# Moving three sets of matmul operands to other byte offsets in SBUF in a two-layer encoder kernel

## The edit

Three constants move operands in SBUF. `A_PHASE` is the byte offset, modulo 2048, at which the shared region `base` starts; it goes from 0 to 64, and so `ahi` and `alo` lie at offset 64 (each of their 22 blocks is 2048 bytes). `C_PAD` puts 192 bytes ahead of `xchi`, which then lies, with `xclo`, at offset 64 + 192 = 256; the tensors behind it and those that share its place move along. `O_PHASE` goes from 0 to 192, the offset of `ohi` and `olo`. The weights (`W_PHASE`) and `xhi`, `xlo` (`X_PHASE`) stay at 0. No instruction is added, removed or reordered.

```diff
-LINE, W_PHASE, X_PHASE, A_PHASE, O_PHASE = 2048, 0, 0, 0, 0
+LINE, W_PHASE, X_PHASE, A_PHASE, O_PHASE = 2048, 0, 0, 64, 192
+C_PAD = 192
...
         o, out = start, []
         for name, shape, dt in items:
+            if name == "xchi":
+                o += C_PAD
             if name == "ohi":
                 o += (O_PHASE - o) % LINE
             out.append(at(name, shape, o, dt))
...
     v_at = m1_at + 3 * 8192
-    xc_at = v_at + 8192
+    xc_at = v_at + 8192 + C_PAD
     sigo_at = xc_at + 2 * 8192
```

## The computation

```python
def conv_gated_mlp(xn, w_up, conv_w, conv_b, w_down):        # D_FF = 2816
    gate, val = jnp.split(xn @ w_up, 2, axis=-1)
    return (jax.nn.silu(causal_dwconv(gate, conv_w, conv_b)) * val) @ w_down
...
    xc = jax.nn.silu(causal_dwconv(xm, ml_conv_w, ml_conv_b)).reshape(bsz, seq, ML_HEADS, ML_HEAD_DIM)
    q = jnp.einsum('bshd,hde->bshe', xc, ml_w_q)
    k = jnp.einsum('bshd,hde->bshe', xc, ml_w_k)
...
    o = jnp.einsum('bckgqj,bcjkd->bcqkgd', p.astype(vb.dtype), vb).reshape(bsz, seq, nq)
    return o @ w_o
...
    for layer in range(DEPTH):                                # DEPTH = 2
        xn = rmsnorm(h, norm_mix_g[layer])
        mix = s5_mlstm_mixer(xn, ...) if layer % 2 == 0 else swa_sink_attention(xn, ...)
        h = h + mix
        h = h + conv_gated_mlp(rmsnorm(h, norm_ffn_g[layer]), ...)
    return rmsnorm(h, norm_final_g)
```

## Where the time went without the edit

| what | value |
|---|---|
| median of 3 runs | 1069.69 us (1069.47 to 1070.51) |
| the profiled execution's own time | 1070.5 us |
| its span in the profile | 1068.7 us |
| TensorE busy (PE) | 1058.3 us, 99% of the span |
| weight loads (PEld) | 866.8 us, 81% |
| VectorE (DVE), ScalarE (ACT), GpSimd (POOL) | 632.3, 464.6, 186.3 us |
| share of the chain that ended last | PE 93%, VectorE 3% |
| granted TensorE clock, mean | 0.998 of full speed |

### One profiled run, no edit

One profiled execution on the slowest core, in us unless ns is written; L12 is line 12 of the kernel. 1 busy time (PEld: TensorE's weight loads), 2 busy tenths in 40 slices (PEclk: granted clock), 3 DMA queues, 4 the chain that ended last, 5 costly groups with the idle time before them and its releaser, 6 DMA issues.

```text
span 1068.7 us, 15530 instructions
## 1 busy us (share of the span) xinstructions
PE 1058.3 (99%) x5552; PEld 866.8 (81%) x5552; DVE 632.3 (59%) x876; ACT 464.6 (43%) x733; POOL 186.3 (17%) x245
## 2 busy tenths in 40 slices
PE   9999999999999999999999999999999999999997
PEld 8787778888888888888888777888888888888886
DVE  6798755567666666633334774756666666643332
ACT  5455664544344444422323665554444444422221
POOL 8998911300000000000000221310000000000000
PEclk9999999999999999999999999999999999999999
DMA  6551025133222222323224111322222222222322
GB/s 231 168 128 40 15 91 197 59 119 118 94 89 92 98 98 98 98 99 118 98 102 144 61 60 41 118 94 100 85 99 93 98 98 98 98 99 99 119 79 79
DMA packets 36459, 107.27 MB, mean 100 GB/s; under 512 B 7808, under 2 KB 10112, under 8 KB 36160
## 3 DMA queue, kind: packets, MB, share of 16 engines
q1 hardware_dynamic: 36416, 106.69, 29.2%
HBM read 102.09 MB, written 3.15 MB: 98 GB/s over the span
## 4 chain that ended last, share of the span: by engine, by line
PE 93%; DVE 3%; ACT 1%; DMA 1%; SPq 1%; issue 1%; POOL 0%; DVEq 0%; ACTq 0%
PE bank L1596 29%; PE bank L1597 29%; PE bank L1598 29%; PE bank L1620 2%; DMA raw<-wstream 1%; PE bank L1986 1%; PE bank L1963 1%; PE bank L1743 1%; PE bank L1808 1%; DVE ssum L1090 0%; SPq L360 0%; PE bank L1707 0%; DVE wlo L1057 0%; DVE gtmp L1109 0%; PE bank L1687 0%
## 5 line engine op out<-in xcount | busy, mean ns | idle before, releaser
L1596 PE MATMUL bank<-xhi,whi 128*128 128x512 f32 x960 | 376.1, 392 | 0.8 <-DVE wlo L1057 0.6
L1597 PE MATMUL bank<-xlo,whi 128*128 128x512 f32 x960 | 373.7, 389 | 0.0
L1598 PE MATMUL bank<-xhi,wlo 128*128 128x512 f32 x960 | 373.6, 389 | 0.0
L1057 DVE TENSOR_TENSOR wlo<-raw,whi 128x1024 fp32r<-128x1024 f32 x177 | 226.0, 1278 | 205.4 <-ACT whi L702 204.8
L702 ACT ACTIVATE whi<-raw 128x1024 fp32r<-128x1024 f32 x177 | 187.1, 1058 | 323.2 <-PE bank L1598 301.0
L1596 PEld LDWEIGHTS bank<-xhi,whi 128*128 128x128 f32 x960 | 180.2, 188 | 40.6 <-DVE wlo L1057 1.0
L1598 PEld LDWEIGHTS bank<-xhi,wlo 128*128 128x128 f32 x960 | 180.2, 188 | 37.4
L1597 PEld LDWEIGHTS bank<-xlo,whi 128*128 128x128 f32 x960 | 180.3, 188 | 37.0 <-issue 0.2
L1596 PE MATMUL bank<-ahi,whi 128*128 128x512 f32 (+1 forms) x374 | 141.0, 377 | 0.0
L1598 PE MATMUL bank<-ahi,wlo 128*128 128x512 f32 (+1 forms) x374 | 140.8, 377 | 0.0
L1597 PE MATMUL bank<-alo,whi 128*128 128x512 f32 (+1 forms) x374 | 140.8, 377 | 0.0
(11 more groups left out here) (264 smaller groups left out, 1052.1 us busy)
## 6 DMA issues: line engine op xcount, KB each, us to landing
raw<-wstream SPq DMA_DIRECT2D x177, 512.0 KB, 3.2
xin<-xT SPq DMA_DIRECT2D x8, 256.0 KB, 6.3
raw<-wstream SPq DMA_DIRECT2D x8, 256.0 KB, 5.6
h<-xT SPq DMA_DIRECT2D x1, 2048.0 KB, 8.4
u_scratch<-uperm SPq DMA_DIRECT2D x1, 1024.0 KB, 5.5
uc<-u_scratch SPq DMA_DIRECT2D x8, 128.0 KB, 4.5
bandsb<-band SPq DMA_DIRECT2D x1, 1024.0 KB, 4.8
outT<-outb SPq DMA_DIRECT2D x2, 512.0 KB, 2.8
```

The lines of the kernel that those rows point to most:

```text
L1057: V.tensor_tensor(wlo[:, t % RING, :], raw[:, t % RAWS, :], whi[:, t % RING, :].bitcast(f32), ALU.subtract).then_inc(lo_done, 1)
L1596: MM(dst, wh, rhi, start=start, stop=False)
L1597: MM(dst, wh, rlo, start=False, stop=False)
L1598: return MM(dst, wl, rhi, start=False, stop=stop)
```

## Timing with the edit

About level: a run takes 0.28% more time than it did.

| | us |
|---|---|
| before, median of 8 runs | 1069.72 (1069.43 to 1070.51) |
| after, median of 8 runs | 1073.06 (1072.36 to 1073.71) |
| ratio after to before | 1.0028, 95% interval 1.0019 to 1.0037 |
| span of the profiled execution, before and after | 1068.7 and 1071.3 |

What follows compares the result with a forecast made beforehand. TensorE, busy 99% of the span, was taken to bound the kernel, so only the distance between 1338 matmuls could change. A saving of 0 to 1.3 us gave 1069.0 us, range 1060 to 1074.

Steps and rivals of the forecast that it cites:

- fixed part: In each TensorE matmul reading moved operands: about 12 ns of the start-to-start distance that do not depend on the columns.
- The likeliest case: On the moved operands' matmuls: the column-independent time stays or loses a nanosecond at most, 0 to 1.3 us, so 1069.0 us.
- leaned to faster: Whole kernel: 0.38 faster by over 0.2%, 0.38 within 0.2%, 0.24 slower, since some column-independent time could be lost.
- the slow side: Moved operands' matmuls: reads do not meet at offset 0; the shift adds 3 ns x 1338 = 4 us, 1073.7 us; slower 0.24.
- 1338 matmuls: TensorE matmuls reading moved operands: down projections 3 x 330 and 3 x 44, attention's output 3 x 64, q/k 3 x 8.

## Looking back

### Why the prediction missed

The cause of the 3.3 us: TensorE's 512-column matmuls start later after one another when the moving operand does not lie at the weights' offset modulo 256 bytes. Before, all lay at 0 and a matmul started every 226.7 ns. With the down projections' operands 64 bytes behind the weights it is 228.9 ns, with the attention's output operands 192 behind it is 233.3 ns: 990 x 2.2 ns + 192 x 6.7 ns = 3.5 us, less 0.3 us that the 132 matmuls of 256 columns gained. Moving the weights and all operands to 64 together gave 1069.86 us, the time of before; moving the weights alone by 192 bytes slowed the 512-column matmuls of every product to 233.3 ns and the kernel to 1095.19 us. So at 512 columns it is the difference that counts, not where an operand or the weights lie.

Point by point:

- The prediction said that TensorE bounds the kernel and that the change can act only through the distance between matmuls. That was right: no wait stands ahead of the matmuls whose operands moved, and their longer distances add up to 3.2 of the 3.3 us.
- It took a fixed part out of every matmul's distance, a part that does not depend on the columns, and said: "The likeliest case is that the fixed part stays, or loses a nanosecond". This was the step that failed. The prediction put 1069.0 us, a hair faster, with 0.24 for slower. The fixed part (226.7 ns less twice the 106.7 ns that 256 columns take, some 13 ns) was there at equal offsets too and went below that in no 512-column row; unequal offsets added 2.2 or 6.7 ns to it. The 12 ns of the prediction came from seven and nine distances, read as 225.7 and 118.9 ns, too few for the rounding of a start; 226.7 and 120.0 over 70 distances and more change nothing in the argument.
- It leaned to faster because there is a fixed part, so there is something to lose. That does not follow: the trace showed one offset for all operands, so it could not say whether that is the good or the bad one. Something was lost in one place only, the 256-column matmuls, and their 132 x 2.2 ns are less than a tenth of what the others cost.
- For the slow side it supposed that at offset 0 two reads do not meet and that the shift adds a quarter of the fixed part. The sign was right; that reads meet is not shown. Its price, 3 ns on all 1338 matmuls or 4 us, came near the 3.3 us by luck, as a mean of unlike terms: 2.2 ns at 64, 6.7 ns at 192, nothing at 256, and a gain at 256 columns.
- It gave all three shifts one rate. 64, 192 and 256 bytes have different prices, and the attention's operands, with 192 of the 1338 matmuls but the worst offset, carried over a third of the loss.

What stays open: which two reads meet, if it is reads that meet. The weight load of the following matmul runs beside each matmul, and the dependence on the difference of the two offsets points to it, but no run took the load away. The weight blocks' own offsets (0, 512, 1024 and 1536 in a tile) make no difference: before the change all 176 `ahi` matmuls with `whi` of the first down projection last 389 ns. That 256 behaves as 0 rests on the 24 q/k matmuls, and only 0, 64, 128, 192 and 256 were measured. At 256 columns the rate is not explained: with the weights alone moved it was 117.7 and then 113.5 ns at one and the same offset.

### What to carry to other kernels

Where TensorE runs matmuls of 512 float32r columns back to back with new weights for each, give the stationary operand (the weights) and the moving one the same start modulo 256 bytes: an offset between them costs here 1% of the matmul's rate at 64 bytes and 3% at 128 or 192, and no busy share, wait or clock shows it. With 256 columns the same offset was a gain of 2% here, so the rule does not go over to other widths unmeasured. Read the rate from the distance between many starts (70 distances resolve 0.2 ns) before and after any change of the SBUF layout, a pad of a few bytes ahead of a region included. Moving everything alike was free in the one case tried, by 64 bytes.

### What the runs showed of the hardware

- The distance between 512-column float32r matmuls with a weight load each was 226.7 ns at an offset difference of 0, 228.9 and 229.0 at 64, 233.3 at 128 and at 192, 226.5 at 256, at a granted clock of 1.00 (the 2.4 GHz level). The three forms of a block share the delay unevenly at 64: durations of 394, 388 and 392 ns for `ahi` with `whi`, `alo` with `whi`, `ahi` with `wlo`, where all were 389.
- The weight load's own record did not change: median 188 ns before, with the change, and with the weights alone moved (in this order below: min/median/max ns, first and last start us). The delay is in the matmuls' starts.

```profile
L1596 PEld LDWEIGHTS bank<-ahi,whi x374: 187/188/192, 446.6 to 1059.8; 128*128 128x128 f32 x187
```

```profile
L1599 PEld LDWEIGHTS bank<-ahi,whi x374: 187/188/190, 446.0 to 1062.4; 128*128 128x128 f32 x187
```

```profile
L1599 PEld LDWEIGHTS bank<-ahi,whi x374: 187/188/189, 456.2 to 1084.5; 128*128 128x128 f32 x187
```

- With 256 columns the sign turns: 120.0 ns at difference 0, 117.8 ns at 64, 117.7 and 113.5 ns at 192.
- The Trainium skill, page "TensorE: Matmul & The Clock Gate", section "Step-by-step: what each phase is for", says that loading the next tile's weights doesn't take SBUF read bandwidth from the running matmul. Here a matmul started every 233.3 ns instead of 226.7 when only the weights had been moved, so the pace does depend on where the weights lie against the moving operand; that does not fit easily, and the measurement decides. Whether it is read bandwidth that the matmuls lose, no run here shows.
